# One gather of joint 8 KB expert rows for each slot, in place of two gathers of 4 KB

**Profile.** One profiled execution on the slowest core, in us unless ns is written; L12 is line 12 of the kernel. 1 busy time (PEld: TensorE's weight loads), 2 busy tenths in 40 slices (PEclk: granted clock), 3 DMA queues, 4 the chain that ended last, 5 costly groups with the idle time before them and its releaser, 6 DMA issues.

```text
span 2744.1 us, 29823 instructions
## 1 busy us (share of the span) xinstructions
PE 2524.4 (92%) x9800; PEld 1702.7 (62%) x9800; DVE 1469.2 (54%) x3160; ACT 910.1 (33%) x2253; POOL 1109.7 (40%) x1172
## 2 busy tenths in 40 slices
PE   7899999987988889998998889999898999989999
PEld 6568655433434446677555555566355888868888
DVE  1723686898877436415877777777655200162000
ACT  2342354445543222432544445432434200132000
POOL 0000576676777620003776665766736000070000
PEclk9999999999999999999999999999998999989999
DMA  6464999999999974567999999999951444423444
GB/s 254 163 256 180 373 420 421 420 418 402 397 419 420 421 310 155 201 229 291 420 420 420 420 421 410 421 421 420 419 239 62 143 151 152 168 78 123 154 153 154
DMA packets 187377, 817.52 MB, mean 298 GB/s; under 512 B 20624, under 2 KB 22720, under 8 KB 154208
## 3 DMA queue, kind: packets, MB, share of 16 engines
q0 software_dynamic: 148864, 549.32, 49.1%
q1 hardware_dynamic: 38368, 266.35, 26.0%
HBM read 814.54 MB, written 1.05 MB: 297 GB/s over the span
## 4 chain that ended last, share of the span: by engine, by line
PE 52%; DMA 17%; POOL 15%; DVE 8%; issue 6%; ACT 1%; ACTq 0%; DVEq 0%; SPq 0%; POOLq 0%
PE work L665 41%; PE acc L665 10%; DMA arena<-experts_down,arena 9%; DMA arena<-experts_up,arena 7%; POOL arena L610 6%; POOL arena L626 6%; DVE arena L1877 3%; POOL mod_row L654 2%; POOL arena L655 2%; DVE small L1697 1%; DVE arena L1785 1%; PE work L753 1%; DMA ring<-stream 1%; DVE arena L1697 0%; DMA c<-consts 0%
## 5 line engine op out<-in xcount | busy, mean ns | idle before, releaser
L665 PE MATMUL acc<-arena 128*128 128x512 f32 (+1 forms) x1900 | 907.5, 621 | 140.8 <-DMA arena<-experts_up,arena 94.3
L1877 DVE SCALAR_TENSOR_TENSOR arena<-arena,acc 128x1024 f32<-128x1024 f32 x512 | 619.1, 1220 | 345.6 <-DMA arena<-experts_down,arena 321.5
L665 PE MATMUL work<-arena,ring 128*128 128x256 f32 (+2 forms) x3524 | 764.3, 378 | 7.3 <-DVE arena L2059 2.1
L665 PEld LDWEIGHTS work<-arena,ring 128*128 128x128 f32 x3524 | 664.9, 190 | 109.4 <-issue 12.6
L665 PEld LDWEIGHTS acc<-arena 128*128 128x128 f32 (+1 forms) x1900 | 351.7, 196 | 594.9 <-issue 474.0
L626 POOL DMA_INDIRECT arena<-experts_down,arena x512 | 495.4, 968 | 250.0 <-issue 133.9
L610 POOL DMA_INDIRECT arena<-experts_up,arena x512 | 492.7, 962 | 213.8 <-issue 145.8
L665 PE MATMUL work<-h,ring 128*128 128x256 f32 (+1 forms) x1440 | 329.6, 383 | 7.0 <-DMA ring<-stream 3.9
L665 PEld LDWEIGHTS work<-h,ring 128*128 128x128 f32 x1440 | 271.3, 195 | 72.5 <-issue 33.9
L1410 ACT ACTIVATE arena<-arena 128x2 f32<-128x2 f32 x256 | 51.9, 203 | 585.4 <-DVE arena L1877 373.4
L665 PE MATMUL work<-lent,ring 128*128 128x256 f32 x992 | 224.2, 379 | 0.0
(11 more groups left out here) (258 smaller groups left out, 1863.1 us busy)
## 6 DMA issues: line engine op xcount, KB each, us to landing
ring<-stream SPq DMA_DIRECT2D x252, 1024.0 KB, 4.9
arena<-experts_down,arena POOLq DMA_INDIRECT x512, 15.1
arena<-experts_up,arena POOLq DMA_INDIRECT x512, 15.1
arena<-na_bias POOLq DMA_DIRECT2D x2, 2048.0 KB, 13.6
arena<-consts POOLq DMA_DIRECT2D x1, 2304.0 KB, 19.4
lent<-consts POOLq DMA_DIRECT2D x2, 1024.0 KB, 12.2
arena<-consts POOLq DMA_DIRECT2D x1, 1816.0 KB, 18.5
x<-x_in SPq DMA_DIRECT2D x1, 1024.0 KB, 5.5
```

The costliest lines, as they stand in the source:

```text
L665: ins = nc.tensor.matmul(o, w, r, start=start, stop=stop, **kw)
L1877: ins = v.scalar_tensor_tensor(row, row, 1.0, tok, ALU.mult, ALU.mult, accum_out=dot[:, n:n + 1])
```

**Old kernel.**

- median of 3 runs: 2745.39 us (2743.15 to 2747.39)
- profiled execution: 2746.01 us, its span 2744.1 us
- PE, DVE, ACT busy: 92%, 54%, 33%
- POOL busy: 40%, 1109.7 us
- L626 gathers of down rows, x512: 495.4 us busy, 968 ns each, 15.1 us from issue to landing
- L610 gathers of up rows, x512: 492.7 us busy, 962 ns each, 15.1 us from issue to landing
- software DMA queue (gathers): 148864 packets, 549.32 MB, 49.1% of 16 engines
- hardware DMA queue (stream): 38368 packets, 266.35 MB, 26.0% of 16 engines
- L1877 dot products waiting for down rows: 321.5 us
- PE accumulation waiting for up rows: 94.3 us

**Computes.**

```python
def chunk(xc):                       # 128 tokens
    q = (xc @ w_query).reshape(PEER_CHUNK, PEER_HEADS, 2, half)
    s = jnp.einsum('thpk,pnk->thpn', q, sub_keys).astype(jnp.float32)
    sv, si = lax.top_k(s, PEER_TOPK)
    ...
    top_s, sel = lax.top_k(cand, PEER_TOPK)
    eidx = jnp.take_along_axis(cidx, sel, axis=-1)
    g = jax.nn.softmax(top_s, axis=-1)
    u = expert_down[eidx]
    vv = expert_up[eidx]
    act = jax.nn.gelu(jnp.einsum('td,thkd->thk', xc, u).astype(jnp.float32), approximate=False)
    return jnp.einsum('thk,thkd->td', (g * act).astype(x.dtype), vv)
```

**Change tried.** On the host, `peer_down[l]` and `peer_up[l]` are concatenated along the feature axis into one table of 2048 columns. The sixteen buffers of 1024 columns become eight of 2048 in the same space, with `down` and `up` as views of the two halves. GpSimd issues one gather a slot, once the row's earlier content has had its up half used; the wait for `dotted` is gone. VectorE and TensorE both wait for the joint landing. Nothing else differs.

```diff
@@ -111,7 +111,6 @@
 HEADS = TT * PEER_HEADS
 ROWS = 8
 GROUP = 2
-UP_BEHIND = 2
 GROUPS = PICKS // GROUP
 TILE_GROUPS = SLOTS // GROUP
 Y_AT = 4
@@ -350,8 +349,8 @@
         rnorm = carve(2 * T)
 
         used[0] = 0
-        down = carve(ROWS, D)
-        up = carve(ROWS, D)
+        rows = carve(ROWS, 2 * D)
+        down, up = rows[:, :, 0:D], rows[:, :, D:2 * D]
         lent_at = used[0]
         qp = carve(HALVES, T)
         sc = carve(TT, HALVES, KEYS)
@@ -479,8 +478,7 @@
 
         block_full = [sem(f"block_full{s}") for s in range(RING)]
         block_free = [sem(f"block_free{s}") for s in range(RING)]
-        down_full = [sem(f"down_full{s}") for s in range(ROWS)]
-        up_full = [sem(f"up_full{s}") for s in range(ROWS)]
+        rows_full = [sem(f"rows_full{s}") for s in range(ROWS)]
         rows_free = [sem(f"rows_free{s}") for s in range(ROWS)]
         bank_full = sem("bank_full")
         bank_free = [sem(f"bank_free{b}") for b in range(4)]
@@ -603,14 +601,6 @@
                     nc.gpsimd.tensor_tensor(h1[:, k, :], gx[:, k, :], rnorm_f, ALU.mult)\
                         .then_inc(sem("h_ffn_pool"), 1)
 
-                def fetch_up(n):
-                    m = l * PICKS + n
-                    if m >= ROWS:
-                        pool.wait_ge(rows_free[m % ROWS], m // ROWS)
-                    pool.indirect_dma_start(up[:, m % ROWS, :], None, experts[2 * l + 1],
-                                            bass.IndirectOffsetOnAxis(ap=expert[:, n:n + 1], axis=0))\
-                        .then_inc(up_full[m % ROWS], 16)
-
                 for n in range(PICKS):
                     if n % TOPK == 0:
                         pool.wait_ge(sem(f"picked{l}"), n // TOPK + 1)
@@ -621,15 +611,12 @@
                             pool.dma_start(c2_c, consts2[:, 0:C2_CONTEXT]).then_inc(sem("c2_loaded"), 16)
                         else:
                             pool.dma_start(c2_v, consts2[:, 0:C2_VECTORS]).then_inc(sem("c2_loaded"), 16)
-                    if n >= ROWS:
-                        pool.wait_ge(sem(f"dotted{l}"), (n - ROWS) // GROUP + 1)
-                    pool.indirect_dma_start(down[:, (l * PICKS + n) % ROWS, :], None, experts[2 * l],
+                    m = l * PICKS + n
+                    if m >= ROWS:
+                        pool.wait_ge(rows_free[m % ROWS], m // ROWS)
+                    pool.indirect_dma_start(rows[:, m % ROWS, :], None, experts[l],
                                             bass.IndirectOffsetOnAxis(ap=expert[:, n:n + 1], axis=0))\
-                        .then_inc(down_full[(l * PICKS + n) % ROWS], 16)
-                    if n >= UP_BEHIND:
-                        fetch_up(n - UP_BEHIND)
-                for n in range(PICKS - UP_BEHIND, PICKS):
-                    fetch_up(n)
+                        .then_inc(rows_full[m % ROWS], 16)
 
                 pool.wait_ge(bank_full, ITEMS["cout" if l == 0 else "cffo"][KD - 1] + 1)
                 if l == 0:
@@ -915,7 +902,7 @@
                     s = (l * PICKS + n) % ROWS
                     at_diag = PLACE[l][n]
                     pe.wait_ge(sem(f"weighed{l}"), n + 1)
-                    pe.wait_ge(up_full[s], 16 * ((l * PICKS + n) // ROWS + 1))
+                    pe.wait_ge(rows_full[s], 16 * ((l * PICKS + n) // ROWS + 1))
                     for a in range(2):
                         mm(y_acc[:, a * 512:(a + 1) * 512], diag[:, at_diag % DIAGS, :], up[:, s, a * 512:(a + 1) * 512],
                            j == 0, l == 0 and j == SLOTS - 1, inc=rows_free[s] if a else None)
@@ -1872,7 +1859,7 @@
                     V.need("tok", l * TT + q // TILE_GROUPS + 1)
                     for n in range(q * GROUP, (q + 1) * GROUP):
                         m = l * PICKS + n
-                        V.need(f"down_full{m % ROWS}", 16 * (m // ROWS + 1))
+                        V.need(f"rows_full{m % ROWS}", 16 * (m // ROWS + 1))
                         row = down[:, m % ROWS, :]
                         ins = v.scalar_tensor_tensor(row, row, 1.0, tok, ALU.mult,
                                                      ALU.mult, accum_out=dot[:, n:n + 1])
@@ -1882,7 +1869,7 @@
                     t, j = divmod(n, SLOTS)
                     m = l * PICKS + n
                     V.need(f"weighed{l}", n + 1)
-                    V.need(f"up_full{m % ROWS}", 16 * (m // ROWS + 1))
+                    V.need(f"rows_full{m % ROWS}", 16 * (m // ROWS + 1))
                     if not any(beside(l, m) for m in range(t * SLOTS, n)):
                         if t:
                             V.full(f"ytr{l}", 2 * t - 1)
@@ -2398,7 +2385,7 @@
         "x_in": a["x"][0].T.reshape(KD, P, T),
         "ctx_in": a["ctx_2"][0].T.reshape(KD, P, T),
         "na_bias": bias_array(a["na_rpb"]),
-        **{f"experts_{n}{l}": a[f"peer_{n}"][l] for l in range(DEPTH) for n in ("down", "up")},
+        **{f"experts{l}": np.concatenate([a["peer_down"][l], a["peer_up"][l]], axis=1) for l in range(DEPTH)},
     }
     arrays = {name: np.ascontiguousarray(value) for name, value in arrays.items()}
     nc = bacc.Bacc("TRN2", target_bir_lowering=False, num_devices=1)
```

**Outcome.** New time over old: 1.0018, so close to no change.

| | before | after |
|---|---|---|
| median of 25 runs | 2745.96 us (2742.02 to 2748.20) | 2750.83 us (2740.26 to 2759.91) |
| profiled execution | 2746.01 us, span 2744.1 us | 2754.23 us, span 2752.3 us |

The ratio is 1.0018, its 95% interval 1.001 to 1.0026: a small loss, clear of noise. The profiled execution after lies 3.4 us above its median, so the two traces differ by 8.2 us where the medians differ by 4.9.

What follows compares the result with a forecast made beforehand. The prediction took the DMA to bound the expert stages at 420 GB/s. A gain of 35 us at most, perhaps 30, less 22 us for shorter reach, gave some 8 us net: 2737 us, range 2700 to 2795.

Steps and rivals of the forecast that it cites:

- Both mechanisms of the sum: Expert stages: faster DMA from 8 KB gathers, 35 us gained at most, against a shorter reach of the gathers, 22 us lost.
- The DMA bounds the expert stages: Both expert stages: DMA moves 420 GB/s at share 1.03 even while PE is busy throughout, so only better DMA or feeding helps.
- 8 KB rows would gain 35 us at most, perhaps 30: Gathers of the expert stages: 8 KB packets move 2.8% more per point of DMA share, so 1278 us become 1243.
- The shorter reach would cost 22 us: Expert stages: rows held until PE used the up half; 10 us of dry queue plus 6 us a stage at its ends.
- The starts of the stages, forecast at 3 us each: Start of each expert stage: three gathers fewer go out ahead, about 3 us lost.
- The ends, forecast at 3 us each: End of each expert stage: last dot and weighting now come behind the last landing, about 3 us lost.
- The moments when the queue runs dry in between, forecast at 10 us: Within the expert stages: the queue stays mostly filled with less cushion; 10 us allowed for moments without queued gathers.
- an average holding time of 9 us: Eight rows, loop some 22 us: landed rows held an estimated 9 us, leaving 12 for a landing that took 12.1.
- The way to the other side that was named: Expert stages: 8 KB gathers no faster, rows held through context work starve DMA for 3%, 2790 us; slower overall had chance 0.40.

**Why the prediction was wrong.**

**The forecast was a gain of 8 us (2737 us), measured was a loss of 4.9 us (2750.83 us, ratio 1.0018, 1.001 to 1.0026).** The measured time lay inside the stated range of 2700 to 2795 us; the direction was missed. Both mechanisms of the sum were there. The main cause of the outcome is that a gathered row is held from its issue until PE has used its second half, with only eight rows in all. The DMA then runs out of work for 36 us where it was 8 before, and the rate of 427 instead of 420 GB/s gives back only 21 to 23 us. A kernel with 4 KB gathers from two tables, in which a down row also waits for PE's use of the up row and the up gather follows its down gather at once, took 2770.37 us, 24.5 us more than before; joining the gathers then gave back 19.5 us.

**The DMA bounds the expert stages: right.** Before, it moved 420 GB/s at a share of 1.03. After, it moves 427 GB/s in the full stretches, and dry time lengthens the stage: stage one, with 25 us of dry time for 6 before, is 7 us longer although its rate is higher. Its margin is thin, though. In the kernel before, the chain of waits from 340 to 440 us is PE for 97% of the time, while the DMA stands at 420 GB/s.

**8 KB rows would gain 35 us at most, perhaps 30: the failed step, a term of the right kind mis-sized.** It was read from megabytes per point of DMA share (0.252 for the stream's 8 KB packets, 0.245 for the gathers' 4 KB). That ratio did carry over, 0.251 after the change. But the sum of the shares was 1.02 to 1.03 when the queue was full before and is 1.01 now, so the share was no fixed budget: the rate rose from 420 to 427 GB/s. 537 MB take 1257 us instead of 1278, 21 us (23 us with the stream that shares the stages, which the sum left out), and joining the 4 KB gathers measured 19.5 us. The Trainium skill, page "DMA: Bandwidth & Descriptors", section "Why small descriptors are slow (HBM only)", gives a fixed overhead of about 3 cycles a packet beside one cycle for 32 bytes. An estimate from that page is 131 cycles for 4 KB and 259 for 8 KB, 1.2% less a byte; the traces show 1.7% in the rate, which agrees in direction and in rough size.

**The shorter reach would cost 22 us: nearly right in sum, wrong in its parts.** By the medians the loss of that 4 KB kernel was 24.5 us (ratio 1.008, so 17 to 26 us). The parts, as the traces of the kernel before and of the change show them:

- The starts of the stages, forecast at 3 us each, cost 6 and 2 us: no gather goes out for 24.60 us until PE has used the first row (344 for 419 GB/s from 310 to 340 us).
- The ends, forecast at 3 us each, cost almost nothing: from the last landing on the chain of waits to the end of PE's last accumulation it is 6.0 us in place of 5.5 in stage one, and 2025.59 to 2037.08 us, 11.5, in place of 9.9 in stage two.
- The moments when the queue runs dry in between, forecast at 10 us, cost 20: 6 us near 570 us, where VectorE began a pair of dots every 6 to 7 us (360 for 418 GB/s from 550 to 590 us), and 14 us more than before at the two changes of token tile.

The forecast took an average holding time of 9 us and found it covered. The spells come from stretches in which rows are held much longer, and an average does not show those.

**Reach is the cause, and not the dot that now stands behind the joint landing.** The same 4 KB kernel keeps separate landings for down and up rows, and its dot waits for the down row alone; still it lost 24.5 us. With seven joint buffers the kernel took 2773.75 us, 22.9 us more than with eight. With a weight ring shortened from four blocks to three to make room, nine buffers took 2782.93 us and eight 2795.99 us, 13.1 us in favour of the ninth. In these three the dot waits for the joint landing as it does in the change.

**What the release alone does.** Making down rows wait for PE's use of the up row, with 4 KB gathers and down rows still two slots ahead, took 2767.95 us, 22.0 us more than before. Taking only the two slots of lead away, with down rows free at their dot, took 2758.85 us, which I had not expected (2743 to 2752 us under my theory). By the order in which the code issues its gathers, the lead let down rows go out eleven slots ahead of PE, and without it nine.

**The way to the other side that was named** had two parts, no faster gathers and starvation for 3% of the stages, 2790 us. Half of it came true: the starvation did (36 us are 2.4% of the two stages' 1483 us), while the gathers were faster.

**Open.** What of the 427 GB/s is owed to longer packets, to one table in place of two and to half as many completion packets was not separated: the gathers' queue has 148864 - 75136 = 73728 packets fewer, which is 512 x 144, so with each gather saved 16 small packets go besides its 128 rows. Open too is the wider spread after the change, 2740 to 2760 us where it was 2742 to 2748 before. Its quick executions show the higher granted clock (0.978 at 2740.26 us, 0.968 at 2759.91 us); whether the clock makes the time or the waits of PE make the clock, no run here tells.

**What to carry to other kernels.**

Where the DMA is the limit, count how many slots ahead of the last consumer its requests can go, the in-order queue that issues them included: joining two buffers into one that is freed at the later use shortens this reach even when the bytes are the same. Here that cost 24.5 us, more than the 19.5 us that the joint gathers gave. Judge the reach by the longest stretch in which a consumer is slower than the DMA and by the start of the stage, not by the average holding time. Take the value of a better packet from the rate of a full stretch; megabytes per point of busy share overstated it, 2.8% for 1.7%.

**What the runs showed of the hardware.**

- An indirect gather of 128 rows costs GpSimd about the same for either row size: 950 to 954 ns with 8 KB rows and 945 to 968 ns with 4 KB rows, on average in the kernels here. Before, with 0.30 us between them, two gathers took 2.48 us a slot, 1.05 MB / 2.48 us = 423 GB/s. So GpSimd was about as tight as the DMA: from 690 to 760 us the chain of waits of the kernel before was its gathers alone,

```profile
by line: POOL arena L626 39.0%; POOL arena L610 37.2%; issue 25.1%
```

  but GpSimd did not set the rate of 420. From 1800 to 1940 us of the same kernel it was busy for 90.74 of 140 us, and its 88 instructions with their gaps fill at most 88 x 1.24 = 109 us, while the DMA moved 421 GB/s:

```profile
1800.00:1940.00 140.00, 127.18 (x449) 83.85 (x447) 104.05 (x208) 35.16 (x109) 90.74 (x88) 0.99 1.02 421
```

- The rate of the full DMA is steady: 418 to 421 GB/s in the windows of 100 us without a dry spell with 4 KB gathers, 426 or 427 with 8 KB, whatever the stream adds. The Trainium skill, page "DMA: Bandwidth & Descriptors", section "Where 436 GB/s comes from", puts the ceiling of the SBUF ports at 435 GB/s and a core's HBM limit at about 358. On this single core the traces show 427, 98% of the first and above the second, which therefore does not bind here.
- The landing of a gather counts the rows under way: 10.3, 12.7 and 15.0 us with seven, eight and nine joint buffers (nine with a ring of three blocks; eight gave 12.7 us with either ring), 2.3 to 2.4 us a row, near the 2.46 us that 1.05 MB take at 427 GB/s.
- A weight ring of three blocks in place of four cost 45 us, with eight joint row buffers in both.
